# Four PSUM banks for scores and two for dense jobs, with the values three steps behind the scores

## The diff under test

The eight PSUM banks were three for scores, two accumulators and three for jobs; they become four, two and two. The product with the values of a step comes three steps after its scores, not two, and VectorE's schedule moves with it by one step. The four buffers of exponentials stay.

```diff
-JOB_BANKS = 3
+JOB_BANKS = 2
...
-            slot = 2 + k % 4 if seg == -2 else 5 + (k - n_front) % 3
+            slot = 2 + k % 4 if seg == -2 else 6 + (k - n_front) % 2
...
-            _at = max(_s.n + 2, JOB["n", _s.G, 0].n + 1)
+            _at = max(_s.n + 3, JOB["n", _s.G, 0].n + 1)
...
     def pe_scores(s):
-        bank, q0 = PS[s.n % 3], s.tg * 512
+        bank, q0 = PS[s.n % 4], s.tg * 512
...
     def pe_pv(s):
         tensor.wait_ge(s_exp, s.n + 1)
-        P, acc = Pbs[s.n % 4], PS[3 + s.acc]
+        P, acc = Pbs[s.n % 4], PS[4 + s.acc]
...
             pe_scores(s)
             for _ in range(QUOTA[s.n] - (16 if s.n == 0 else 0)):
                 next(dense)
-            if s.n >= 2:
-                pe_pv(STEPS[s.n - 2])
+            if s.n >= 3:
+                pe_pv(STEPS[s.n - 3])
+        pe_pv(STEPS[-3])
         pe_pv(STEPS[-2])
         pe_pv(STEPS[-1])
...
-            P, bank = Pbs[s.n % 4], PS[s.n % 3]
+            P, bank = Pbs[s.n % 4], PS[s.n % 4]
...
-        for n in range(2, N_STEPS + 2):
+        for n in range(3, N_STEPS + 3):
             while pos < len(DENSE) and DENSE[pos].n <= n - 1:
                 dve_job(DENSE[pos])
                 pos += 1
-            s = STEPS[n - 2]
+            s = STEPS[n - 3]
```

More of the change, by code:

```diff
@@ L942, in dve_cmp @@
     def dve_cmp(s):
-        c, acc = s.c, PS[3 + s.acc][:, 0:388].rearrange("p (i c) -> p i c", i=4)
+        c, acc = s.c, PS[4 + s.acc][:, 0:388].rearrange("p (i c) -> p i c", i=4)
         vector.wait_ge(s_pv, s.n + 1)
@@ L975, in dve_unit @@
         vector.tensor_copy(O_st[:, 1 if s.kind == "s" else 2, :, s.hl, :],
-                           PS[3 + s.acc][:, 0:260].rearrange("p (i c) -> p i c", i=4)).then_inc(s_O, 1)
+                           PS[4 + s.acc][:, 0:260].rearrange("p (i c) -> p i c", i=4)).then_inc(s_O, 1)
         if s.kind == "s" and s.hl == 3:
```

## The program it belongs to

```python
h = rmsnorm(x, norm_w)
h_a, b_a, c_a, z_a, q, k_c, v_c, k_s, v_s, k_w, v_w, g_nsa, z_b, g_mix = split(h @ w_in)
y_a = short_conv_mixer(h_a, b_a, c_a, z_a) @ w_proj_a      # b * conv3(c * h_a) * silu(z_a), 1024 wide
# attention, 16 heads of 64 in 4 groups of 4, ALiBi penalties, causal; three branches for each head:
#   compressed: softmax(q . kc) . vc, 127 blocks of 32 keys, through a small MLP
#   selected:   softmax over the 8 blocks of 64 keys with the greatest importance, by the
#               compressed weights summed over the 4 heads of a group
#   window:     softmax over the last 512 keys
o_b = sum of the three branches, each times its gate
y_b = (o_b * silu(z_b)) @ w_proj_b
x = x + (sigmoid(g1) * y_a + sigmoid(g2) * y_b) @ w_out
return rmsnorm(x, final_norm_w)
```

## Baseline

| | |
|---|---|
| time, median of 3 runs | 1146.51 us |
| lowest and highest run | 1142.49, 1236.21 us |
| the profiled execution | 1145.71 us, span 1144.7 us |
| TensorE busy (matmuls) | 1088.5 us, 95% |
| ScalarE busy | 682.7 us, 60% |
| VectorE busy | 577.8 us, 50% |
| GpSimd busy | 277.6 us, 24% |
| granted TensorE clock | 0.994 to 0.999 on all cores |

### One profiled run, no edit

The page is one execution under the profiler, slowest core; times in us unless marked ns, Lnnn a source line. Parts: engine busy times, 40 slices in busy tenths (PEclk is TensorE's granted clock), DMA queues, the critical chain, the costliest instruction groups (busy, mean ns, idle before and its releaser), DMA issues.

```text
span 1144.7 us, 29296 instructions; the slowest of 8 cores (1136.0 to 1144.7 us)
## 1 busy us (share of the span) xinstructions
PE 1088.5 (95%) x10248; PEld 648.1 (57%) x10248; DVE 577.8 (50%) x1220; ACT 682.7 (60%) x1309; POOL 277.6 (24%) x333
## 2 busy tenths in 40 slices
PE   3799999999999999989999999999999999999997
PEld 1357666665666665666666566666554444444443
DVE  2736465544557454465455457565543233633236
ACT  3953677777767877767787776777772111421113
POOL 0200244050450513055325036260507000000000
PEclk9999999999999999999999999999999999999999
DMA  9970400012110200131020007211306922820006
GB/s 229 236 125 3 73 15 22 18 32 44 40 35 26 44 21 7 44 60 37 21 52 13 11 21 126 57 27 41 103 20 163 190 62 78 273 92 1 1 1 221
DMA packets 39496, 76.77 MB, mean 67 GB/s; under 512 B 4915, under 2 KB 24115, under 8 KB 39099
## 3 DMA queue, kind: packets, MB, share of 16 engines
q0 software_dynamic: 10224, 27.41, 14.4%
q1 hardware_dynamic: 29131, 47.48, 13.3%
HBM read 85.52 MB, written 16.78 MB: 89 GB/s over the span
## 4 chain that ended last, share of the span: by engine, by line
PE 89%; issue 3%; DMA 2%; DVE 2%; ACT 2%; SPq 1%; DVEq 0%; ACTq 0%; POOLq 0%
PE psb L690 19%; PE psb L502 19%; PE psb L585 13%; PE psb L612 9%; PE psb L455 8%; PE psb L663 5%; PE psb L476 5%; PE psb L588 2%; PE psb L464 2%; DMA s_xt<-x 2%; PE psb L574 1%; PE psb L606 1%; PE psb L591 1%; ACT s_Pb L795 1%; PE psb L557 1%
## 5 line engine op out<-in xcount | busy, mean ns | idle before, releaser
L795 ACT ACTIVATE s_Pb<-psb 128x512 bf16<-128x512 f32 (+1 forms) x864 | 462.5, 578 | 188.4 <-PE psb L589 96.0
L502 PE MATMUL psb<-s_hT,s_wc 128*128 128x512 bf16 x1024 | 262.6, 378 | 0.0
L612 PEld LDWEIGHTS psb<-s_V,s_Pb 128*128 128x128 bf16 x3296 | 189.9, 97 | 120.2 <-issue 18.2
L612 PE MATMUL psb<-s_V,s_Pb 128*128 128x65 bf16 x3296 | 240.0, 193 | 8.0 <-ACT s_Pb L795 6.9
L585 PE MATMUL psb<-s_Q,s_KS 104*128 104x512 bf16 (+3 forms) x576 | 191.4, 346 | 1.8 <-DVE s_Q L888 1.8
L1099 POOL TENSOR_TENSOR s_prod<-s_O_st,s_coef 128x768 f32<-128x768 f32 x64 | 96.0, 1500 | 321.1 <-DVE s_coef L986 321.1
L502 PEld LDWEIGHTS psb<-s_hT,s_wc 128*128 128x128 bf16 x1024 | 91.9, 97 | 82.1 <-issue 1.8
L455 PE MATMUL psb<-s_hT,s_wa 128*128 128x512 bf16 x512 | 127.8, 382 | 10.5 <-DVE s_hT L913 7.4
L690 PE MATMUL psb<-s_hT,s_wt 128*128 128x512 bf16 x512 | 122.4, 382 | 2.2 <-DVE s_O_st L975 2.2
L975 DVE COPY s_O_st<-psb 128x260 f32<-128x260 f32 x128 | 54.5, 426 | 92.7 <-PE psb L612 84.0
L585 PE MATMUL psb<-s_Q,s_KW 104*128 104x384 bf16 (+2 forms) x384 | 100.3, 287 | 0.0
(11 more groups left out here) (125 smaller groups left out, 1554.6 us busy)
## 6 DMA issues: line engine op xcount, KB each, us to landing
s_xt<-x SPq DMA_DIRECT2D x16, 512.0 KB, 17.9
s_wc<-w_conv POOLq DMA_DIRECT2D x32, 256.0 KB, 6.4
s_wt<-w_tail POOLq DMA_DIRECT2D x16, 512.0 KB, 18.6
s_xr<-x SPq DMA_DIRECT2D x16, 512.0 KB, 5.4
out<-s_os SPq DMA_DIRECT2D x16, 512.0 KB, 3.5
s_wa<-w_att POOLq DMA_DIRECT2D x14, 512.0 KB, 9.7
scr_a<-s_oas SPq DMA_DIRECT2D x32, 128.0 KB, 1.8
scr_b<-s_obs SPq DMA_DIRECT2D x16, 256.0 KB, 2.2
```

The costliest lines, as they stand in the source:

```text
L502: mm = tensor.matmul(bank[:, :], wc[s][:, k, :], hT[:, k, tcols(j.b)], start=(k == 0), stop=(k == 7))
L612: mm = tensor.matmul(acc[:, i * 65:(i + 1) * 65], P[:, at:at + 128], V2s[s.g % 2][:, p.kt, vb, :], start=(s.first and p.off == 0 and i == ...
L795: scalar.activation(P[:, 0:s.width], bank[:, 0:s.width], AF.Exp).then_inc(s_exp, 1)
```

## Timing with the edit

The kernel needs nearly the same time, 0.22% more.

The changed kernel took 1147.14 us (median of 12 runs) beside 1144.97 us for the kernel before on the same chip: a ratio of 1.0022, 95% interval 1.0012 to 1.0032. By that ratio it is 2.5 us slower, a difference small but clear of the measurement. Runs in which one die stood at a much lower clock are left out of all ratios.

The account below looks back on a forecast made before the run. TensorE was taken to bound the attention stretch, with some 20 us idle. From 1146.5 us, 10 were won and 8 lost; as the lowest earlier run was 1142.5, the forecast was 1144 us, range 1132 to 1158.

Parts of the forecast that it names:

- What bounds the kernel: Attention stretch: TensorE sets the time, busy 95 to 99 per cent; idle time of some 20 us of 800 caps the gain.
- The gain from the exponentials: Attention value products: TensorE's waits for exponentials, 6.9 us openly plus 18.2 us in weight loads, partly hidden; 10 us won.
- The waits for accumulator copies: Attention stretch: waits of 4.8 and 2.2 us stay, since values and copies move together.
- The cost of the ring: Dense jobs' banks: about 0.5 us lost behind short selection transposes in each of 16 segments, some 8 us with other places.
- The spacing of jobs: Dense jobs: usually three portions, over 3 us, pass before a bank is needed; a Q bank is free after 2.2 us.
- strongest way to a slower kernel: Convolution chains: bank waits of 0.2 us in some 240 jobs, 48 us, giving 1184 us; slower by over 2% got 0.08.
- the likeliest case: Whole kernel: 10 us won and 8 us lost from 1146.5, said as 1144 us; within 2% got 0.89.

## Review

### Why the prediction was wrong

**The main cause.** The attention part runs in 16 segments, one for each group of heads and block of 512 queries; its stretch from the first exponential to the last is the measure here, as a mean of the 8 cores in one execution. The change trades two large terms that nearly cancel. Two banks instead of three in the ring that dense jobs (projections, convolution, transposes) take in turn cost 11.2 us of this stretch (755.3 to 766.6 us with that edit alone on the kernel before; the whole kernel 1.0091 times as long). The step of slack between an exponential and its values, with the fourth score bank, gives back 10.0 us (766.6 to 756.6). What is left is 1.2 us more in the stretch, and the kernel measured 1147.14 us beside 1144.97. What turned this rest from a small gain to a small loss is TensorE's clock, which fell behind the new stalls: moving the transposes of the outputs in three segments of the changed kernel, so that they no longer wait, also took away the low clock there, and the stretch became 753.7 us, less than before.

**What bounds the kernel: right.** TensorE was named, with some 20 us of idle time to win from. It stays the busy engine, and the gains and losses found in these runs are waits of it, or its clock.

**The gain from the exponentials: right in size, partly by luck.** The prediction counted 10 us. Waits of the value product for exponentials fell from 6.9 us to none and those of its weight loads from 18.2 to 4.7 us, and against the ring of two alone the stretch fell by 10.0 us. The fourth bank without the extra step gained nothing (766.3 us). But the 10.0 us is a net of things that the prediction did not have: the accumulator waits below fell too, and there are 21 low-clock stretches instead of the 12 with the ring alone, at 1.6 us each over 8 cores. Counted without those, an estimate, the step gives 11.8 us.

**The waits for accumulator copies: wrong in part.** They were said to stay at 4.8 and 2.2 us, since values and copies move together. The second stayed (2.0 us), the first fell to 1.6 us. It is the extra step that does it: with the values three behind and nothing else the wait was 1.3 us, with the ring of two alone 4.6, and with the ring of two and the fourth bank 4.6. Why it falls no run shows.

**The cost of the ring: near in size, wrong in place.** The prediction put 8 us on it, 0.5 us in each of 16 segments, where the bank of a Q job (a projection for Q) is needed behind the short selection transposes. It measured 11.2 us, of which some 2.4 are low clock (12 stretches in 8 cores, 1.6 us each), so some 8.8 are waits. They lay elsewhere: nothing in segments 2, 6 and 10, 0.2 us in 3, 7 and 11, but 1.6 to 2.8 us in each of segments 0, 1, 5, 9 and 12. With the ring cut alone TensorE waited 4.1 us in four waits of convolution jobs for the bank of a job of the projection z, read by ScalarE and then VectorE, 2.3 us in six for Q copies, and 1.5 us once for a K copy. The spacing of jobs, "over 3 us", was enough on average; what costs is the few places where a bank that is read twice in turn (z by ScalarE and then VectorE, Q and K by two copies each), or a VectorE busy with a selection, meets a portion of dense work that needs it. The prediction's strongest way to a slower kernel, read-outs of the convolution chains through ScalarE and then VectorE, waited for at every job, was near: such read-outs are waited for, but mostly those of z jobs, and at a few places, not at 240. The whole ring cost a quarter of its 48 us.

**What was left out: later selection and outputs.** Every value one step later also makes the selection and GpSimd's combined outputs later. With the lag alone, ring of three kept, TensorE waited 1.4 us for the selection of segment 0 and 4.0 us for outputs, and the stretch was 2.3 us longer in spite of the slack. It has 21 low-clock stretches, as many as the change, and counted without them (4.2 us per core, an estimate) it is 1.9 us shorter than before. In the change the transposes of segment 0's selection wait 2.8 us, where the lag alone made 1.4 and the ring alone 1.5.

**The step that failed: the clock had no term.** The changed kernel has 21 stretches of 3.4 us at half clock (1.2 GHz) in the attention part of its 8 cores, 2.6 per core; before had none there, only one right behind the end in 6 cores. One costs 1.6 us: segment 4 took 25.3 us in the two cores without, and 26.8 to 26.9 in the six with it, by the same program. That makes some 4.2 us per core (2.6 x 1.6), of which the one no longer there at the end, 6 of 8 cores, gives back 1.2, about the 1.4 by which the tail is shorter. Counted without them, an estimate from these numbers, the stretch would be 3 us shorter than before (1.2 - 4.2), where the prediction had 2 (8 - 10). They begin right behind stalls: moving the outputs' transposes behind the last job of three segments took away the wait for GpSimd, which was 2.6 us in three waits, and with it every low stretch of these three segments, and the stretch fell to 753.7 us, below that of the kernel before.

**The same in the whole time.** The stretch alone does not make the kernel slower: in the two profiled executions the shorter tail takes back its 1.2 us, and what is left is a start that came 2.2 us later. But the span and clock of every core were kept for more executions. In ten of the changed kernel a core took 1141.9 us on average at a mean clock of 0.9928, in five of the kernel before 1141.3 us at 0.9962, on a chip where it took about as long. The time lost to the clock, (1 - clock) x span, is then 8.2 us beside 4.3. Without it, an estimate, the changed kernel would take 1133.7 us beside 1137.0: some 3 us shorter, as in the stretch. The waits went the way that was forecast, and the clock took back more.

**The forecast itself.** 1144 us was said, from 1146.5 - 10 + 8 shaded down by the lowest run; 1147.14 lies in the range of 1132 to 1158, and within 2% was right. The direction was not: the terms of the likeliest case came to 2 us faster, and they are 1.2 us slower in the stretch. A difference of two terms near 10 us, one of them off by 3, does not carry a sign, least of all with a third effect of 4 us left out.

**What stays open.** In the profiled execution the attention part began at 98.0 us, not 95.7, as six of the cores ran at half clock for 3.4 to 6.8 us from about 83 us on. The changed kernel with its selection one job later, with the same front and banks, began at 95.0, and the ring of two with four score banks and values two behind at 100.2, so this moves by itself from one execution to another. Whether the change makes it likelier is not shown. Nor is what about a stall brings the clock down: at the same place, with the same waits, some cores of the changed kernel kept it and others did not.

### What to carry to other kernels

Banks moved from one queue to another are not free because the average spacing looks wide: find the items whose bank is read twice in turn, or by an engine that is busy with something long, and time the shortest run of work between two uses of that bank. Slack between a producer and its consumer pays more with the buffer that lets the producer run on (1.5 us instead of 0.3 in the segments where nothing else interfered), and everything scheduled by the consumer's end (here selections and combined outputs) slides with it and needs a new place. When both sides of a trade are near 10 us of 1145, run each half alone before believing the sum, and give the granted clock a line of its own: here it cost some 4 us behind stalls of up to 2.8 us each, more than the whole difference that was forecast.

### What the runs showed of the hardware that was not expected

- The clock can fall behind waits that are each well under a microsecond. In core 4 of the changed kernel three waits of 0.24, 0.67 and 0.67 us stood between 320 and 323 us, and from 323 us TensorE had 3.4 us at 1.2 GHz; with the outputs' transposes moved, the waits near there were 0.59, 0.23 and 0.45 us, and it stayed at 2.4 GHz. These waits do not decide it alone: cores 2 and 3 of the changed kernel had the same three, to 0.01 us, and stayed at 2.4 GHz. The Trainium skill, TensorE: Matmul & The Clock Gate, section A second HAM failure mode: psum-queue depth-cycling, tells of a kernel in which brief idling between groups of matmuls, as it cycles through PSUM banks, brings the clock down and up again. These traces agree, for six of eight cores at this place, and one such stretch cost 1.6 us.
- The same stall does not bring it down in every core: after segment 0's 2.8 us wait seven of eight cores fell, and core 0 did not (32.7 us for the segment, 34.0 to 34.4 in the others).
- Where neither the clock nor a transfer of weights interferes, the stages repeat to a few hundredths of a microsecond, over cores and chips: segments 2 and 3 took 50.3 and 64.3 us in all three kernels with four banks and three steps. A difference of 1 us in such a stage is then readable from one profile, where the whole time needs many runs. In segment 1, where the weights are sometimes waited for, the cores of the kernel before already differ by 2.5 us (44.9 to 47.4).
